# VectorE sums a gate step out of PSUM before its dot products instead of after them

**Profiler page.** One profiled execution on the slowest core, in us unless ns is written; L12 is line 12 of the kernel. 1 busy time (PEld: TensorE's weight loads), 2 busy tenths in 40 slices (PEclk: granted clock), 3 DMA queues, 4 the chain that ended last, 5 costly groups with the idle time before them and its releaser, 6 DMA issues.

```text
span 4186.3 us, 52990 instructions
## 1 busy us (share of the span) xinstructions
PE 4138.9 (99%) x20315; PEld 3580.1 (86%) x20315; DVE 2070.1 (49%) x2590; ACT 1430.6 (34%) x1827; POOL 2403.9 (57%) x737
## 2 busy tenths in 40 slices
PE   8999999999999999999999999999999999999998
PEld 7888888877887888888899999999988888888887
DVE  4400045111122021227867888878736666666665
ACT  4322222333233122232345555555522222222223
POOL 4444433433333434433467777887767777777774
PEclk9999999999999999999999999999999999999999
DMA  4233322222223333323348999999987888878883
GB/s 181 97 122 123 117 100 85 101 81 81 90 91 133 121 110 118 111 81 140 116 143 335 371 370 382 362 363 371 386 348 307 322 321 323 322 312 325 325 322 130
DMA packets 211906, 904.21 MB, mean 216 GB/s; under 512 B 18225, under 2 KB 100465, under 8 KB 117105
## 3 DMA queue, kind: packets, MB, share of 16 engines
q1 hardware_dynamic: 64080, 460.35, 29.9%
q0 software_dynamic: 41472, 302.01, 18.5%
q10 hardware_dynamic: 106272, 140.95, 9.4%
HBM read 835.05 MB, written 68.19 MB: 216 GB/s over the span
## 4 chain that ended last, share of the span: by engine, by line
PE 92%; POOL 2%; ACT 1%; DMA 1%; issue 1%; DVE 1%; ACTq 1%; DVEq 0%; SPq 0%; POOLq 0%
PE bank L1888 15%; PE bank L1889 15%; PE bank L1890 15%; PE bank L1911 8%; PE twin L1911 8%; PE twin L2212 4%; PE bank L2212 4%; PE twin L2214 4%; PE bank L2214 4%; PE bank L2216 4%; PE twin L2216 4%; POOL low L543 2%; DMA raw<-weights 1%; PE twin L2183 1%; PE twin L1889 1%
## 5 line engine op out<-in xcount | busy, mean ns | idle before, releaser
L543 POOL TENSOR_TENSOR low<-raw,high 128x2048 fp32r<-128x2048 f32 x431 | 2003.6, 4649 | 1598.3 <-ACT high L644 1596.9
L644 ACT ACTIVATE high<-raw 128x2048 fp32r<-128x2048 f32 x432 | 827.9, 1916 | 2325.8 <-PE bank L1890 939.1
L1889 PE MATMUL bank<-x_low,high 128*128 128x512 f32 (+1 forms) x1888 | 721.2, 382 | 0.0
L1888 PE MATMUL bank<-x_pack,high 128*128 128x352 f32 (+1 forms) x2048 | 667.5, 326 | 12.7 <-POOL low L543 9.2
L1890 PE MATMUL bank<-x_pack,low 128*128 128x352 f32 (+1 forms) x2048 | 664.2, 324 | 0.0
L1888 PE MATMUL bank<-x_high,high 128*128 128x512 f32 x1632 | 636.9, 390 | 0.0
L1890 PE MATMUL bank<-x_high,low 128*128 128x512 f32 x1632 | 635.0, 389 | 0.0
L1889 PE MATMUL bank<-low_pack,high 128*128 128x352 f32 x1792 | 578.1, 323 | 0.0
L1889 PEld LDWEIGHTS bank<-x_low,high 128*128 128x128 f32 x1888 | 355.1, 188 | 63.0
L1888 PEld LDWEIGHTS bank<-x_pack,high 128*128 128x128 f32 x2048 | 385.8, 188 | 18.0 <-issue 13.5
L1890 PEld LDWEIGHTS bank<-x_pack,low 128*128 128x128 f32 x2048 | 385.5, 188 | 0.0
(11 more groups left out here) (279 smaller groups left out, 5977.9 us busy)
## 6 DMA issues: line engine op xcount, KB each, us to landing
raw<-weights SPq DMA_DIRECT2D x433, 1024.0 KB
act_dram<-act_out ACTq DMA_DIRECT2D x128, 192.0 KB
retrieved_dram<-stage ACTq DMA_DIRECT2D x48, 512.0 KB
act_in<-act_dram ACTq DMA_DIRECT2D x32, 768.0 KB
gates_in<-retrieved_dram ACTq DMA_DIRECT2D x32, 768.0 KB
gates_dram<-sgu_act ACTq DMA_DIRECT2D x32, 256.0 KB, 2.0
gate_in<-gates_dram ACTq DMA_DIRECT2D x32, 256.0 KB, 2.6
xt<-x_t SPq DMA_DIRECT2D x4, 1024.0 KB, 10.8
```

The source lines that it names most:

```text
L543: nc.gpsimd.tensor_tensor(low[:, slot, :], raw[:, slot, :], high[:, slot, :].bitcast(F32), ALU.subtract).then_inc(low_done, 1)
L644: nc.scalar.activation(high[:, slot, :], raw[:, slot, :], ACT.Copy).then_inc(high_done, 1)
L1888: nc.tensor.matmul(o, high[:, slot, w], xh, start=(k == 0), stop=False)
L1889: nc.tensor.matmul(o, high[:, slot, w], xl, start=False, stop=False)
```

**Old kernel.**

| | before |
|---|---|
| median of 3 runs | 4193.62 us (4190.72 to 4204.54) |
| profiled execution | 4188.1 us, span 4186.3 us |
| PE busy | 4138.9 us (99%) |
| DVE busy | 2070.1 us (49%) |
| ACT busy | 1430.6 us (34%) |
| POOL busy | 2403.9 us (57%) |
| the stage from 2220 to 2500 us: PE, DVE, POOL busy | 279.16, 238.83, 214.85 us of 280 |
| the same, DMA share and rate | 0.99, 368 GB/s |

**Reference program.**

```python
def block(args):
    hb, ib, gb = args                       # tokens, chosen experts, gates
    u = jnp.take(expert_u, ib, axis=0)
    act = jnp.einsum('td,thkd->thk', hb, u)
    wgt = gb * jax.nn.gelu(act, approximate=False)
    vv = jnp.take(expert_v, ib, axis=0)
    return jnp.einsum('thk,thkd->td', wgt, vv)
```

**Change tried.** In VectorE's loop over the units, the sum of a step now comes right behind the masks of the next step and before the dot products of the unit. `gate_sum(at_step)` waits, as before, until TensorE has made the gate matmuls of that step.

```diff
                 if at_step + 1 < STAGES * STEPS:
                     gate_hits(at_step + 1)
+                if at_step < STAGES * STEPS:
+                    gate_sum(at_step)
                 while dots < dots_by(n + 1):
                     dot(dots)
                     dots += 1
-                if at_step < STAGES * STEPS:
-                    gate_sum(at_step)
```

**After the run.** Slower: a run takes 2.2% more time than it did.

| | before | after |
|---|---|---|
| median | 4193.72 us (4 runs, 4190.72 to 4204.54) | 4284.32 us (4 runs, 4281.68 to 4287.69) |
| ratio | | 1.0217 (95% interval 1.0204 to 1.0229) |
| span of the profiled execution | 4186.3 us | 4282.5 us |

The kernel is 90.6 us slower. The last gate matmul starts at 3103.7 us of the span and the first at 2220.6 (before: 3009.6 and 2220.5), so the stage of the gate steps grew from 789.1 to 883.1 us, by 94.0 of the 96.2 us that the two profiled spans lie apart.

What follows compares the result with a forecast made beforehand. TensorE was taken to bound the gate-step stage at 8.23 us a step; a new loop of 11.25 us in 48 two-dot steps adds 144 us, less some 8 us of existing waits, about +135: 4326 us, range 4260 to 4352.

Steps and rivals of the forecast that it cites:

- TensorE bounds the stage: Gate-step stage, 2220 to 3010 us: TensorE needs 8.23 us a step, waited only 8.0 us; change wins at most about 8.
- masks end before the gate matmuls: VectorE, one column: masks done at 2751.77 us, gate matmuls end about 2753.3, so VectorE will wait for TensorE.
- one-dot steps hide it: One-dot steps: the fetch waits for a dot of the iteration before and hides, so they stay at 8.23 us.
- the fetch in the loop at 2.77 us: GpSimd's fetch between dot and low part in two-dot steps: 2.77 us of a loop of 11.25 us.
- 48 x 3.0 us less 8 us: Two-dot steps: 48 lose 3.0 us each, 144 us, less some 8 us of existing waits: about +135 us.
- The rival of the forecast: GpSimd's low parts run ahead of columns, fetch occupying much less than 2.77 us: 4192 us; within 0.3%: chance 0.08.

**Why the prediction was right in its direction and its chain, and too large by 42 us.**

Forecast: 4326 us (+132), range 4260 to 4352. Measured: 4284.3 us (+90.6), inside.

**The main cause.** GpSimd works in order: low part of a weight tile, then one or two fetches of expert rows, then the next low part. In a step with two dots the second fetch refills the buffer that the first dot reads. The moved sum waits until TensorE's gate matmuls of this step have ended and then takes 1.22 us, and only then comes the first dot. This closes a loop from one column's start to the next: sum, dot, fetch, low part. One pass through it, with the one-dot step that follows, is called a turn below. The loop takes about 9.3 us, where a column with its gate matmuls takes 8.16. TensorE's waits for a low part rose from 6.4 to 76.7 us. With the sum in front of the dots but one row fetched less far ahead, so that no fetch before a low part waits for the current step's dots, the kernel took 4193.5 us, as before the change (4193.7). With the sum moved only in two-dot steps it took 4283.6 us, only in one-dot steps 4192.2 us.

**Right: TensorE bounds the stage, so there was nothing to win.** It waited 8.0 us in the stage before, and no kernel here came out measurably below the one before.

**Right: masks end before the gate matmuls, so VectorE will wait.** Its waits in front of the sum went from 1.3 to 80.1 us, 48 of them.

**Right: one-dot steps hide it.** Only 47 waits for low parts arose, and the sum moved in one-dot steps alone cost nothing.

**Wrong in size: the fetch in the loop at 2.77 us.** The forecast read the fetch from a single turn of the chain of waits, and that turn had the rarer long one; so every turn was to lose 3.0 us. In 39 of the 48 turns the fetch stands in the chain for 0.94 us, and 35 of the columns behind it took 1.5 us more than TensorE's own 8.16 us, 53.7 us together. It was to be seen before the change: in that trace, of the 49 fetches that GpSimd began beside a dot, 40 took 0.94 us and nine 2.4 to 2.8 us.

**Wrong in the other direction: the clock was left out.** In the nine turns with the long fetch TensorE idled 28.0 us in all, 3.1 us each, and then ran at the lower clock for the start of the column. In the turn measured (two steps, 21.18 us against TensorE's own 16.32) 4.86 us were lost: 3.04 us of waiting, 0.3 us at the start of the column as in every turn, and the 1.5 us that remain by the clock. In two of the nine the lower clock lasted longer, 5.7 and 6.0 us. The nine columns took 46.5 us more than 9 x 8.16 us.

**The sum closes.** Two more columns, shortly before 2985 and 3006 us, lost 7.1 us when VectorE was late: one of its masks took 5.5 us beside a low part, just behind the products of the extra rows. The other 49 columns took 8.16 us each. Together 53.7 + 46.5 + 7.1 = 107 us above 95 x 8.16 us in the stage; in the kernel before it was 13.5 us. The difference is the 94 us by which the stage grew. The forecast's 48 x 3.0 us less 8 us, 136 us, had too much in most turns and too little in nine. That the measured time lies inside its range is partly luck, because these two errors offset each other: with the fetch alone put at 0.94 us the same sum gives 48 x 1.2 less 8, some 50 us, 4243 us, below the range.

**Wait or work?** Both are needed for the full loss. With the wait alone in front of the dots the kernel took 4228.9 us, 38 us above before. The loop without the sum is about as long as TensorE's step, and what is left is mostly the nine turns with the long fetch, which took 29.8 us more than TensorE's own time.

**The rival of the forecast**, low parts that run far enough ahead of the columns, did not hold: the fetch is as short as that rival had it in 39 turns, but the loop is still more than 1 us longer than the column (9.3 against 8.16 us).

**What to carry to other kernels.**

Before an engine's off-path work is reordered, ask which of its results another in-order engine waits for, and what stands behind that wait in the other engine's queue. VectorE had about 1.4 us of slack a step, but a wait for the latest event of the step (the gate matmuls) in front of the earliest needed result (the first dot) turned that slack into a loop with no room. Where such a loop is closed, cut it at the cheapest place: one row of fetch distance undid all of a 2.2% loss. And take a term that will be multiplied by 48 from the group's distribution, not from one turn of the chain.

**What the runs showed of the hardware that had not been expected.**

**VectorE and GpSimd lock each other out, in either direction, when VectorE reads two operands from SBUF.** The dots of slot rows have one operand in PSUM, the memory that TensorE's products go to (`wide`), and always took 2.27 to 2.29 us, also while a low part ran. The dots of extra rows have both in SBUF, where the kernel keeps its other tiles (`wide_extra`). Where they began before a low part they took 2.28 us, as all of them do in the kernel after; in a kernel whose extra rows were begun two slots later most began behind the start of a low part and took up to 6.00 us, each until 2.15 to 2.17 us after the end of the low part. The other way round, the low part waits too: it took 6.31 us instead of 4.62 when such a dot had begun just before it, here with the sum in front and one row fetched less far ahead:

```profile
2602.80 2.28 DVE L1735 SCALAR_TENSOR_TENSOR fetched<-fetched,wide_extra 128x2048 f32<-128x2048 f32 x1
2603.26 6.31 POOL L543 TENSOR_TENSOR low<-raw,high 128x2048 fp32r<-128x2048 f32 x1 [1.13 <-ACT high L644]
```

And the fetch took 2.75 us instead of 0.94 us. In the kernel after:

```profile
2859.58 2.29 DVE L1735 SCALAR_TENSOR_TENSOR fetched<-fetched,wide_extra 128x2048 f32<-128x2048 f32 x1
...
2859.93 2.75 POOL L577 DMA_INDIRECT fetched<-expert_u,slot_i  x1 [6.46 <-DVE fetched L1735]
```

This is a slot row's fetch (L577), so the long time isn't one of extra rows' fetches; it comes from the dot beside it. All nine fetches begun beside such a dot took 2.4 to 2.8 us and ended 0.8 us after it; the 39 begun beside a slot row's dot took 0.93 to 0.95 us.

The masks, with two SBUF operands too, took 0.65 us where nothing collided and up to 5.77 us with a low part at work. VectorE's 126 us of additional busy time come from there: 93 us from the first masks (the lines below), 33 us from the second ones (64.5 and 97.1 us). Before and after, 2220 to 3110 us:

```profile
L1705 DVE TENSOR_TENSOR hit<-iota,idx_t 128x512 f32<-128x512 f32 x95 | 180.4, 1899 | 131.7 <-ACT rows L1087 131.6
L1705 DVE TENSOR_TENSOR hit<-iota,idx_t 128x512 f32<-128x512 f32 x95 | 273.3, 2877 | 21.0 <-ACT rows L1087 20.8
```

The Trainium skill, "SBUF — State Buffer", section "SBUF: two separate sides", says that VectorE with two SBUF inputs and a GpSimd operation that reads SBUF contend for a port pair, an exclusive lock, held for the whole instruction by whichever began first. For the low part, which reads SBUF, the traces agree in both directions (dots 2.28 to 6.00 us, low part 4.62 to 6.31 us). The fetch falls under that rule only if it counts as an operation that reads SBUF, by the row numbers that it takes from there; no run tested that. Behind the nine long turns of this kernel stands the dot beside the fetch, and not a price of fetching an extra row.

**A wait of TensorE can cost more than its own time.** In the kernel after, TensorE's clock stayed at 1.00 through turns with idle times of 1.2 to 1.6 us each (2220 to 2690 us), and fell to the lower level (1.2 GHz) behind all nine idle times of 3.0 to 3.7 us and one of 2.3 us: three matmuls took 0.88 us instead of 0.48 for about 3 us (in two cases about 6), and the granted clock of 2690 to 2862 us was 0.90. The length of the idle time alone does not decide it. With the wait alone in front of the dots, the clock fell behind six of eight idle times of 1.9 us, and not behind one of 2.6 us; with the extra rows begun two slots later it fell behind seven of fourteen of 1.9 to 2.0 us. What decides between them these runs do not show.
